# Weight casts from DRAM to DRAM by stripes of partitions instead of by rows of the weight matrix

### Which function is being tuned?

```python
h = modulate(rmsnorm(x, norm1_g), sh1, sc1)
z = h @ w_in                      # 1024 x 8208: q k | v | o | u | v_sgu | gates | i f
q, k = split(silu(centred_conv(qk, conv_w, conv_b)))
hA = mlstm(q, k, v, gates) + flip(mlstm(flip(q), flip(k), flip(v), ...))   # 4 heads of 256
y_a = rmsnorm_per_head(hA) * mh_g * sigmoid(o_a)
y_b = gelu(u) * (w_s @ layernorm(gelu(v_sgu)) + b_s)    # chunks of 128 positions
mix = sigmoid(gate_a) * y_a + sigmoid(gate_b) * y_b
x = x + g1 * (mix @ w_out)
h2 = modulate(rmsnorm(x, norm2_g), sh2, sc2)
x = x + g2 * (square(relu(h2 @ w1)) @ w2)               # 1024 -> 4096 -> 1024
out = rmsnorm(x, normf_g)
```

### Which lines change?

The host hands the weights over a second time, laid out partition by partition as the bf16 copies are. A cast then takes a stripe of 16, 32 or 64 partitions, whose rows are contiguous on both sides, in place of some rows of the weight matrix with all 128 partitions. The number of casts, their bytes, their order and the copies that result are the same.

| cast | number | rows read before | rows read after | written at a stretch, before and after |
|---|---|---|---|---|
| `wq_d` | 48 | 256 of 1 KB | 32 of 8 KB | 512 B, 4 KB |
| `wg_d` | 32 | 256 of 1 KB | 16 of 16 KB | 512 B, 8 KB |
| `wo_d`, `w1_d` | 20 | 512 of 2 KB | 64 of 16 KB | 1 KB, 8 KB |
| `w2_d` | 16 | 256 of 4 KB | 64 of 16 KB | 2 KB, 8 KB |

```diff
+    w_qkv = din("w_qkv", [4, 3, 128, 2048])
+    w_og = din("w_og", [4, 128, 4096])
...
-    w_out = din("w_out", [D, D])
-    w1 = din("w1", [D, 4 * D])
-    w2 = din("w2", [4 * D, D])
+    w_out = din("w_out", [2, 128, 4096])
+    w1 = din("w1", [8, 128, 4096])
+    w2 = din("w2", [8, 128, 4096])
...
             if kind == "q":
-                dst, c0, rr = wq_d[h][j][:, 2 * m:2 * m + 2, :], (0, 1024, 2048)[j] + h * 256, R("wq_d", h, j, m)
+                ps_ = slice(32 * m, 32 * m + 32)
+                dst, src, rr = wq_d[h][j][ps_].rearrange("p a b -> p (a b)"), w_qkv[h][j][ps_], R("wq_d", h, j, m)
             else:
-                dst, c0, rr = wg_d[h][:, 2 * m:2 * m + 2, j * 256:(j + 1) * 256], (3072, 6144)[j] + h * 256, R("wg_d", h, j, m)
-            DMA("pool", dst, w_in[m * 256:(m + 1) * 256, c0:c0 + 256].rearrange("(kc p) n -> p kc n", p=128), [], [rr], gs_, pace=after)
+                ps_ = slice(64 * j + 16 * m, 64 * j + 16 * m + 16)
+                dst, src, rr = wg_d[h][ps_].rearrange("p a b -> p (a b)"), w_og[h][ps_], R("wg_d", h, j, m)
+            DMA("pool", dst, src, [], [rr], gs_, pace=after)
...
-                casts.append((wo_d[j][:, 4 * m:4 * m + 4], w_out[m * 512:(m + 1) * 512, j * 512:(j + 1) * 512].rearrange("(kc p) n -> p kc n", p=128), R("wo_d", j, m)))
+                casts.append((wo_d[j][64 * m:64 * m + 64].rearrange("p a b -> p (a b)"), w_out[j][64 * m:64 * m + 64], R("wo_d", j, m)))
...
-                casts.append((w1_d[j][:, 4 * m:4 * m + 4], w1[m * 512:(m + 1) * 512, j * 512:(j + 1) * 512].rearrange("(kc p) n -> p kc n", p=128), R("w1_d", j, m)))
+                casts.append((w1_d[j][64 * m:64 * m + 64].rearrange("p a b -> p (a b)"), w1[j][64 * m:64 * m + 64], R("w1_d", j, m)))
             for m in range(2):
-                r0 = j * 512 + m * 256
-                casts.append((w2_d[j][:, 2 * m:2 * m + 2], w2[r0:r0 + 256, :].rearrange("(f p) n -> p f n", p=128), R("w2_d", j, m)))
+                casts.append((w2_d[j][64 * m:64 * m + 64].rearrange("p a b -> p (a b)"), w2[j][64 * m:64 * m + 64], R("w2_d", j, m)))
...
+    def kp(w):
+        w = np.asarray(w, f)
+        return np.ascontiguousarray(w.reshape(-1, 128, w.shape[1]).transpose(1, 0, 2).reshape(128, -1))
```

More of the change, by code:

```diff
@@ L1317, in host_inputs @@
         "bsp": np.ascontiguousarray(np.asarray(b_s[0], f).T),
-        "w_out": np.ascontiguousarray(w_out[0], dtype=f),
-        "w1": np.ascontiguousarray(w1[0], dtype=f),
-        "w2": np.ascontiguousarray(w2[0], dtype=f),
+        "w_qkv": np.stack([np.stack([kp(w_in[0][:, c0 + h * 256:c0 + h * 256 + 256]) for c0 in (0, 1024, 2048)]) for h in range(4)]),
+        "w_og": np.stack([kp(np.concatenate([w_in[0][:, c0 + h * 256:c0 + h * 256 + 256] for c0 in (3072, 6144)], axis=1)) for h in range(4)]),
+        "w_out": np.stack([kp(w_out[0][:, j * 512:(j + 1) * 512]) for j in range(2)]),
+        "w1": np.stack([kp(w1[0][:, j * 512:(j + 1) * 512]) for j in range(8)]),
+        "w2": np.stack([kp(w2[0][j * 512:(j + 1) * 512]) for j in range(8)]),
         "nfgb": bc(normf_g),
```

### Where does the old version spend its time?

The page is one execution under the profiler, slowest core; times in us unless marked ns, Lnnn a source line. Parts: engine busy times, 40 slices in busy tenths (PEclk is TensorE's granted clock), DMA queues, the critical chain, the costliest instruction groups (busy, mean ns, idle before and its releaser), DMA issues.

```text
span 2389.8 us, 48923 instructions; the slowest of 8 cores (2376.5 to 2389.8 us)
## 1 busy us (share of the span) xinstructions
PE 2196.4 (92%) x14754; PEld 1332.4 (56%) x15024; DVE 1397.5 (58%) x3059; ACT 1125.2 (47%) x2268; POOL 960.1 (40%) x1159
## 2 busy tenths in 40 slices
PE   3599999979899999999977899999999999999997
PEld 0244454445556655555543466666666666666664
DVE  1278777768788878778868833333333343333332
ACT  1445555448666666657655533333333333333332
POOL 1456666402167666657666612112222221222221
PEclk9799999989999999999999999999999999999998
DMA  8844544214755655555565621111111111111000
GB/s 251 245 111 104 142 133 129 63 41 69 90 80 75 125 113 101 114 117 102 98 178 177 197 95 42 54 54 54 49 50 54 54 54 54 54 54 52 29 19 36
DMA packets 143771, 221.78 MB, mean 93 GB/s; under 512 B 16468, under 2 KB 96916, under 8 KB 139032
## 3 DMA queue, kind: packets, MB, share of 16 engines
q1 hardware_dynamic: 105656, 188.98, 25.1%
q0 software_dynamic: 37856, 29.66, 11.6%
HBM read 197.90 MB, written 79.71 MB: 116 GB/s over the span
## 4 chain that ended last, share of the span: by engine, by line
PE 73%; DVE 9%; issue 7%; DMA 5%; POOL 2%; ACT 2%; SPq 1%; DVEq 0%; POOLq 0%; ACTq 0%
PE ps L357 71%; DVE arena L397 6%; DMA arena<-x 2%; POOL arena L392 2%; PE ps L369 2%; ACT arena L377 2%; SPq L350 1%; DMA arena<-lngb 1%; DVE arena L392 1%; DMA hf_d<-arena 1%; DVE arena L652 0%; POOL arena L389 0%; DVEq L1255 0%; DVE arena L389 0%; DMA arena<-hf_d 0%
## 5 line engine op out<-in xcount | busy, mean ns | idle before, releaser
L357 PE MATMUL ps<-arena 128*128 128x512 bf16 (+6 forms) x13730 | 2152.4, 320 | 168.2 <-DVE arena L397 50.9
L357 PEld LDWEIGHTS ps<-arena 128*128 128x128 bf16 (+1 forms) x14000 | 1271.8, 98 | 1009.7 <-issue 253.4
L392 POOL TENSOR_TENSOR arena<-arena 128x1 f32<-128x1 f32 (+3 forms) x654 | 708.9, 1092 | 1049.7 <-ACT arena L377 359.0
L397 DVE SCALAR_TENSOR_TENSOR arena<-ps,arena 128x256 bf16<-128x256 f32 (+6 forms) x1474 | 606.2, 414 | 613.4 <-ACT arena L377 487.9
L377 ACT ACTIVATE arena<-ps 128x256 f32<-128x256 f32 (+2 forms) x966 | 490.7, 523 | 832.7 <-PE ps L357 686.5
L377 ACT ACTIVATE arena<-arena 128x514 bf16<-128x514 f32 (+5 forms) x558 | 403.8, 733 | 301.2 <-DVE arena L397 97.3
L377 ACT ACTIVATE arena<-ps,arena 128x512 f32<-128x512 f32 (+3 forms) x512 | 253.0, 519 | 113.6 <-DVE arena L956 32.0
L397 DVE SCALAR_TENSOR_TENSOR arena<-arena 128x256 bf16<-128x256 f32 (+2 forms) x257 | 277.8, 1081 | 46.8 <-POOL arena L392 20.7
L392 DVE TENSOR_TENSOR arena<-ps,arena 128x512 bf16<-128x512 f32 (+4 forms) x294 | 169.5, 583 | 127.9 <-PE ps L357 126.0
L389 POOL TENSOR_SCALAR arena<-arena 128x1 f32<-128x1 f32 (+2 forms) x317 | 152.6, 483 | 128.2 <-ACT arena L377 95.1
L397 DVE SCALAR_TENSOR_TENSOR arena<-arena,ps 128x514 f32<-128x514 f32 x240 | 178.8, 745 | 34.0 <-PE ps L357 31.7
(11 more groups left out here) (17 smaller groups left out, 96.3 us busy)
## 6 DMA issues: line engine op xcount, KB each, us to landing
arena<-x SPq DMA_DIRECT2D x64, 512.0 KB, 4.7
arena<-w_ada SPq DMA_DIRECT2D x8, 2048.0 KB, 10.5
hf_d<-arena SPq DMA_DIRECT2D x128, 128.0 KB, 3.7
arena<-hf_d SPq DMA_DIRECT2D x128, 128.0 KB, 2.8
w_d<-w POOLq DMA_DIRECT2D x32, 512.0 KB, 6.9
out<-arena SPq DMA_DIRECT2D x32, 512.0 KB, 3.4
arena<-w_d SPq DMA_DIRECT2D x13, 1024.0 KB, 6.1
arena<-w_in SPq DMA_DIRECT2D x12, 1024.0 KB, 28.6
```

The lines of the kernel that those rows point to most:

```text
L357: ins = e.matmul(o_, l_, r_, start=st, stop=sp)
L392: return E(eng, lambda e, o_=o_, a_=a_, b_=b_, op=op: e.tensor_tensor(o_, a_, b_, op), reads, writes, 0.6 if op == ALU.pow else vcost(eng, ...
L397: e.scalar_tensor_tensor(o_, a_, sc, b_, op0, op1), reads, writes, vcost("dve", o_))
```

### How fast was the old version?

| | before |
|---|---|
| median time | 2402.65 us |
| the profiled execution: its time | 2391.43 us |
| the profiled execution: span of the slowest core | 2389.8 us |
| PE (TensorE) busy | 2196.4 us (92%) |
| DVE / ACT / POOL busy | 1397.5 / 1125.2 / 960.1 us |
| PE busy, 120 to 480 us (the tiles) | 342.25 of 360 us |
| PE busy, 480 to 1440 us (the heads) | 871.19 of 960 us |
| PE busy, 1480 to 2390 us (feed-forward) | 888.06 of 910 us |
| DMA share in these three | 42%; 45 to 59%; 14% |

### What was predicted before the run?

TensorE was taken to bound the kernel from about 85 to 1220 us; 3 to 6 us from transfers and under 2 us from issues were summed as 4 to 8 us off 2402.65 us, about 2397 us, range 2380 to 2409 us.

### Faster or slower?

Run time went down by 0.7%.

| | before | after |
|---|---|---|
| median time, 10 runs each | 2411.24 us | 2393.01 us |
| ratio after/before, undisturbed runs | | 0.993, 95% interval 0.991 to 0.9949 |
| profiled execution: span of the slowest core | 2389.8 us | 2386.9 us |
| PE busy | 2196.4 us (92%) | 2228.0 us (93%) |
| POOL busy | 960.1 us | 940.4 us |

The account below looks back on a forecast made before the run.

Parts of the forecast that it names:

- only transfers on the chain: From about 85 to 1220 us, only transfers the chain waits for can turn freed DMA time into kernel time.
- the sum: Whole kernel: 4 to 8 us off 2402.65 us, about 2397 us.
- the list of transfers on the chain: Loads of x, 1.6%, and stores of hf_d, 1.1% of 1350 us (22 and 15 us); 3 to 6 us come back.
- The premise that TensorE bounds the kernel: From about 85 to 1220 us TensorE bounds the kernel, with matmuls 59% of the chain of waits.
- no cast and no load of a cast copy is waited for: Casts are issued far ahead of their readers and land after 5 to 7 us; landing sooner releases nothing sooner.
- the average load: Longer rows at least halve the casts' 11.6% of 16 engines' span, freeing over 130 us per DMA engine.
- the issue: On GpSimd, perhaps 0.1 us less in each of 116 cast issues, 12 us of engine time, under 2 us gained.
- The other side: Rows of 8 to 16 KB delay stores or reloads of hf_d, 0.3 us in 160 steps: 48 us, about 2450 us.

### Why the range held and the gain was three times the forecast

**The main cause.** The change gains 0.7% (0.51 to 0.9%), about 17 us, mainly because casts of short rows (1 KB read, 512 B written) no longer run beside two bursts of loads, in each of which the chain waits for a transfer. The larger part, some 10 us, is made at the start, where the chain waits for the load of lngb, the gain of the layernorm of the gating branch: it landed after 26.9 us in the mean of the cores and lands after 18.0 us now; the first tile is done 10.3 us earlier. With the new layout (long rows) for the first four of 116 casts alone, lngb landed after 18.1 us, the first tile was done 10.4 us earlier, and the ratio to the kernel before was 0.9965 (0.9944 to 0.9986); with the new layout for all but these four, the start was as before and the ratio 0.9971 (0.9954 to 0.9987). With the old layout everywhere but the first three casts issued some 20 to 30 us later, lngb landed after 15.8 us. The second burst is the load of head 1's weights at the end of head 0's forward scan: the stretch from the first store of hf_d to its first reload was 116.1 us and is 112.9 us; with 20 casts around it in long rows it was 112.5 to 112.7 us on every core. The two places make 13.5 us of the 17 (12 to 22), and where the rest lies is not known. In the profiled executions the cores are 14.2 us ahead in their mean at the first reload of hf_d and 10.2 us at the end, since cores 4 to 7 gave some back in between.

**What was right, and what was luck.** The forecast said that only transfers on the chain could turn freed DMA time into time, and both places of the gain are such transfers: the load of lngb at the start, and stores, reloads and one load beside head 1's weights. The median of 2393.01 us lies in the range of 2380 to 2409 us, and a time within 2% was given 0.93; but the range held by its width of 29 us and not by the sum, which named 4 to 8 us (its terms, 3 to 6 and under 2, make 3 to 8) and lacked the largest term. For the stores of hf_d, together with the loads of x, 3 to 6 us were forecast; the place of hf_d gave 3.4 us (116.1 less 112.7 us, with all but the first four casts new).

**The step that failed: the list of transfers on the chain.** The sum named the loads of x (1.6%) and the stores of hf_d (1.1%), and passed over the largest DMA entry among the same shares, the load of lngb with 2.0% of 1350 us, 27 us. It begins at 85.85 us on core 4, half a microsecond after the first cast is issued at 85.3 us. The premise that TensorE bounds the kernel from about 85 us on hid it: from 85 to 160 us the load had 36.4% of core 4's chain and the matmuls 24.1%. That load gave 9 us and the start 10 us, more than all that was counted; the forecast of 2397 us was a gain of 5.65 us. The loads of x gave nothing that shows behind the first tile: from the first store of a tile's result to the last there are 369.5 us before and 368.9 us after.

**A premise that holds on the core that was read and not on all: no cast and no load of a cast copy is waited for.** The forecast had the chain of the slowest core, core 4, which names none. From 90 to 1440 us the chains of five other cores do: the load of head 1's `wq_d` held core 7 for 11.63 us, casts of feed-forward weights held cores 0 and 6 for 9.81 and 11.02 us (at 1178 and 1184 us), and loads of `wg_d` held five cores for 6.5 to 7.6 us each. After, no cast is on a chain, and loads of `wg_d` are on three (7.2 to 10.4 us). Only the first of these lies at a place of the gain; for the others no gain shows: from the first reload of hf_d to the last store of out there are 1728.2 us before and 1728.3 us with all but the first four casts new.

**A term that was mis-sized and did not matter: the average load.** Longer rows were to halve the casts' share of the DMA engines at least and free over 130 us of each. Packets fell from 37856 to 4896, but the share only from 11.6% to 8.0%, 86 us of 2390. That average has little to do with the gain: 24 casts of 116 hold both places, and behind the second the trace shows nothing more gained (3.7 us ahead at the first reload of hf_d, 3.6 us at the end, with all but the first four casts new).

**Another: the issue.** It was put at 0.1 us less for each of 116 issues and under 2 us in sum. It fell by 0.19 to 0.21 us, 20 us less of GpSimd's busy time (960.1 to 940.4 us). With all but the first four casts new, 25 of these shorter issues lie in the tiles without the help at the start, and the cores came 0.2 to 0.8 us ahead through them, so the judgement that the issue is off the chain stands.

**The other side.** Rows of 8 to 16 KB were to hold stores and reloads of hf_d behind them, to 2450 us. The stores' median landing went from 3.7 to 3.3 us, the reloads' from 2.8 to 3.1 us; the first effect is the opposite, the second too small to show in the stretch of head 0.

**Why short rows are worse.** With the same pieces of 1 KB in and 512 B out, read from one dense block instead of rows 32,832 bytes apart, a packet took 74 ns instead of 117 ns, lngb landed after 20.7 us, and 7.4 of the 10.4 us at the start were gained. The number of pieces is so the smaller part here, and where they are read the larger; whether for the distance of the rows, or because w_in is read by the start's loads at the same time and the dense block is a tensor of its own, no run tells. It is one execution, over eight cores. The Trainium skill, in "DMA: Bandwidth & Descriptors", section "Why small descriptors are slow (HBM only)", gives a fixed cost for each small piece as the reason; the run with dense reads shows that such a cost explains at most a third of the delay here. That casts issued behind lngb get engine time before it lands fits the same page, section "Queues, rings and completion order", by which a DMA engine takes turns between the queues that have work: from 85 to 113 us on core 4 the casts' queue had 17.5% of the engines.

**What stays open.** How short rows on one queue delay a load on the other by 9 us, when they take 4.9 us of each engine's time before (17.5% of 28 us) and 2.4 us after, was not followed further; the shares are means over 16 engines, and a load ends with the last of them.

### What carries over to other kernels?

Short rows cost the kernel little that shows over most of the 1135 us of casts, and some 13 us beside two bursts: look in the trace for the few loads that the chain waits for, and see what else is on the DMA engines in just that stretch. Count every DMA entry of the chain's shares, the largest first, do not stop at those that fit the change's name, and read the chains of all cores. Handing weights over in the order in which they are read brought most of the gain at the start even with small pieces (7.4 of 10.4 us). Moving background transfers out of one burst helped less than giving them long rows, where they ran in pairs soon after (of 10.5 us at the first tile 3.6 us were left at the 32nd).

### What did the runs show of the hardware that was not expected?

- A cast's DMA time depends on where it reads: 117 ns for a packet of 1 KB in and 512 B out with the rows 32,832 bytes apart in a tensor that other loads read too, 74 ns for the same packet from a dense block of its own (core 4, 85 to 113 us).
- Packets at an eighth of the number saved only three tenths of the casts' DMA time (11.6% to 8.0%).
- In the kernel after, cores 4 to 7 gave back part of the gain: from the first to the last reload of hf_d they took 707.5 us against 697.3 us before, while cores 0 to 3 took 696.5 against 698.6 us. The granted clock of cores 4, 5 and 7 was lower from 860 to 1060 us (0.97, 0.98 and 0.97 before, 0.93, 0.94 and 0.95 after). The windows of core 4 (us, busy of the engines, granted clock, DMA share, GB/s), before:

```profile
860.00:1060.00 200.00, 186.91 (x1225) 113.89 (x1246) 158.27 (x359) 130.01 (x264) 127.08 (x222) 0.97 0.53 109
```

  and after:

```profile
860.00:1060.00 200.00, 187.36 (x1192) 111.36 (x1191) 153.43 (x346) 125.42 (x254) 120.40 (x216) 0.93 0.48 108
```

  With the first four casts alone, or all but them, cores 4 to 7 took 695.4 and 698.6 us there. In each of the eight timed runs of after behind the ratio, cores 4 to 7 ended later than cores 0 to 3, by 3.7 to 14.3 us (means of four), and in the one profiled execution of before by 2.3 us. Whether the change or the chip does this was not tried.
